# A two-layer hybrid backbone with an expert-choice MoE: gather transposes sorted by shape, a context scatter on 128 rows, and the final norm's sums between the last scatters

## The edit

Four edits. `gather` works on two groups at a time: four transposes of latent rows (128 rows) into banks 6 and 7, then, in the first layer, four of context rows (64 rows), where before the two kinds alternated. In the first layer the second half of the next pair's gather stands behind the third down product, not behind the sixth, and ScalarE's copies move likewise. The first layer's last context scatter contracts over 128 partitions; the added 64 rows of `yc` are zeros and of `slot_c` are -1, which matches no position. In the second layer the final norm's sum over block k follows scatter k + 2 of the last pair, and only the last two stand behind all scatters.

```diff
+            def final_sum(k):
+                pe.wait_ge(sig["fin_sq"], k + 1)
+                pe.matmul(ps[:, 0, :], cst("ones_d"), ex[:, k % 2, 0:LAT], start=k == 0,
+                          stop=k == KD - 1).then_inc(sig["fin_mm"], 1)
...
-                    for g in groups:
-
-                        pe.wait_ge(sig["e_xev", l], cnt * 4 + max(g - 1, 0))
-                        for y in range(2):
-                            d0 = P * (2 * g + y)
-                            mm = pe.transpose(ps[:, 6 + g % 2, XW * y:XW * y + P], xt[:, d0:d0 + P], cst("ident"))
-                            if both:
-                                mm = pe.transpose(ps[:, 6 + g % 2, XW * y + P:XW * y + 192], xc[0:64, d0:d0 + P],
-                                                  cst("ident", 64)[:, 0:64])
-                        mm.then_inc(sig["e_xmm", l], 1)
+                    for g0 in groups[::2]:
+
+                        pe.wait_ge(sig["e_xev", l], cnt * 4 + g0)
+                        for y in range(4):
+                            d0, bank, c0 = P * (2 * g0 + y), 6 + y // 2, XW * (y % 2)
+                            mm = pe.transpose(ps[:, bank, c0:c0 + P], xt[:, d0:d0 + P], cst("ident"))
+                        for y in range(4 if both else 0):
+                            d0, bank, c0 = P * (2 * g0 + y), 6 + y // 2, XW * (y % 2) + P
+                            mm = pe.transpose(ps[:, bank, c0:c0 + 64], xc[0:64, d0:d0 + P], cst("ident", 64)[:, 0:64])
+                        mm.then_inc(sig["e_xmm", l], 2)
...
-                                if dn == 3 and pair + 1 < PAIRS and not both:
+                                if dn == 3 and pair + 1 < PAIRS:
                                     gather(1 - buf, pair + 1, range(2, 4))
...
-                        if pair + 1 < PAIRS and both:
-                            gather(1 - buf, pair + 1, range(2, 4))
...
                             pe.matmul(ps[:, 6 + dt % 2, :], yl[:, P * dt:P * dt + P], s_lat, start=True,
                                       stop=True).then_inc(sig["e_sc", l], 1)
+                            if pair + 1 == PAIRS and dt >= 2:
+                                final_sum(dt - 2)
...
-                        pe.matmul(ps[:, 2 + 2 * (dt % 2), 0:CTX], yc[0:64, P * dt:P * dt + P], s_ctx[0:64, :], start=True, stop=True)
+                        pe.matmul(ps[:, 2 + 2 * (dt % 2), 0:CTX], yc[:, P * dt:P * dt + P], s_ctx, start=True, stop=True)
...
-            for k in range(KD):
-                pe.wait_ge(sig["fin_sq"], k + 1)
-                pe.matmul(ps[:, 0, :], cst("ones_d"), ex[:, k % 2, 0:LAT], start=k == 0,
-                          stop=k == KD - 1).then_inc(sig["fin_mm"], 1)
+            for k in (KD - 2, KD - 1):
+                final_sum(k)
...
-                        if more and not both:
+                        if more:
                             take_gather(1 - half_p, pp * 2 + half_p + 1, range(2, 4))
                         for i in range(NI):
                             take_y(1, i)
-                        if more and both:
-                            take_gather(1 - half_p, pp * 2 + half_p + 1, range(2, 4))
...
+                    dve.memset(slot_c[64:P, :], -1.0)
...
-                            dve.tensor_scalar(s_ctx[0:64, :], iota_of[0][0:64, 0:CTX], slot_c[0:64, PAIRS - 1:PAIRS], None,
+                            dve.memset(yc[64:P, :], 0.0)
+                            dve.tensor_scalar(s_ctx, iota_of[0][:, 0:CTX], slot_c[:, PAIRS - 1:PAIRS], None,
                                               ALU.is_equal).then_inc(sig["e_s", l], 1)
```

## What the kernel has to compute

```python
def expert_choice_ffn(h, w_router, w_gate, w_up, w_down):
    B, N, D = h.shape
    cap = EC_CAPACITY_FACTOR * N // N_EXPERTS
    aff = softmax_f32(jnp.einsum('bnd,de->bne', h, w_router))
    g, idx = lax.top_k(jnp.swapaxes(aff, 1, 2), cap)
    bi = jnp.arange(B)[:, None, None]
    xe = h[bi, idx]
    a = jnp.einsum('becd,edf->becf', xe, w_gate)
    up = jnp.einsum('becd,edf->becf', xe, w_up)
    y = jnp.einsum('becf,efd->becd', jax.nn.silu(a) * up, w_down)
    y = y * g[..., None].astype(y.dtype)
    return jnp.zeros_like(h).at[bi, idx].add(y)
...
        h = h + g2 * expert_choice_ffn(u, w_router[l], w_gate[l], w_up[l], w_down[l])
        if need_ctx:
...
            hc = hc + g2c * expert_choice_ffn(uc, w_router[l], w_gate[l], w_up[l], w_down[l])
    return rms_norm(h, final_g)
```

## The kernel as it stood

| | |
|---|---|
| median of 3 runs | 2129.32 us (2129.12 to 2131.73) |
| the profiled execution's own time | 2135.05 us |
| its span in the profile | 2133.2 us |
| busy share PE / PEld / DVE / ACT / POOL | 92% / 58% / 32% / 24% / 16% |
| granted TensorE clock, mean | 0.972 |
| chain that ended last | PE 70%, DMA 12%, DVE 6%, issue 4% |
| bytes moved | 525.46 MB, 246 GB/s over the span |

### One profiled run, no edit

The page is one execution under the profiler, slowest core; times in us unless marked ns, Lnnn a source line. Parts: engine busy times, 40 slices in busy tenths (PEclk is TensorE's granted clock), DMA queues, the critical chain, the costliest instruction groups (busy, mean ns, idle before and its releaser), DMA issues.

```text
span 2133.2 us, 40679 instructions
## 1 busy us (share of the span) xinstructions
PE 1953.7 (92%) x18156; PEld 1235.5 (58%) x18156; DVE 686.1 (32%) x1327; ACT 509.1 (24%) x1118; POOL 344.1 (16%) x200
## 2 busy tenths in 40 slices
PE   6999989989879999999999899989894999988896
PEld 4656657755445665666666556557642666655553
DVE  3085367762520000000001525368735111111113
ACT  3001246640402111211121311236612111110012
POOL 0004037730000111001100005037700000000000
PEclk9999989999989999999999999989997999999999
DMA  9431110071499999999997312110045999999994
GB/s 400 177 130 40 40 40 2 2 276 80 179 369 421 406 401 405 399 390 385 391 356 301 135 63 74 40 40 2 1 158 212 374 427 426 427 427 426 428 427 175
DMA packets 43738, 525.46 MB, mean 246 GB/s; under 512 B 5232, under 2 KB 5232, under 8 KB 13488
## 3 DMA queue, kind: packets, MB, share of 16 engines
q1 hardware_dynamic: 35136, 492.21, 56.2%
q0 software_dynamic: 6992, 25.43, 3.7%
q10 hardware_dynamic: 1440, 5.24, 0.6%
HBM read 506.88 MB, written 15.99 MB: 245 GB/s over the span
## 4 chain that ended last, share of the span: by engine, by line
PE 70%; DMA 12%; DVE 6%; issue 4%; PEld 3%; ACT 3%; POOL 2%; SPq 0%; ACTq 0%; DVEq 0%; PEldq 0%; POOLq 0%
PE ps L881 16%; PE ps L576 11%; PE ps L875 8%; PE ps L887 8%; PE ps L754 6%; PE ps L594 4%; DMA ring<-in_w_exp 4%; DMA arena<-in_w_exp 4%; PE ps L697 4%; DMA ring<-in_w_mod 2%; PE ps L715 2%; PE ps L998 2%; POOL arena L1737 2%; PE ps L731 2%; DMA u<-in_w_exp 2%
## 5 line engine op out<-in xcount | busy, mean ns | idle before, releaser
L576 PE MATMUL ps<-u,ring 128*128 128x512 f32 (+1 forms) x800 | 277.2, 507 | 0.0
L1737 POOL TENSOR_SCALAR arena<-arena,rsum 128x768 f32<-128x768 f32 (+3 forms) x120 | 216.5, 1819 | 289.0 <-DVE rsum L1534 240.3
L576 PEld LDWEIGHTS ps<-u,ring 128*128 128x128 f32 x800 | 151.9, 190 | 124.2 <-issue 116.1
L1662 DVE SCALAR_TENSOR_TENSOR arena<-arena,ps 128x512 f32<-128x512 f32 x40 | 27.4, 685 | 555.1 <-ACT arena L1223 555.1
L881 PE MATMUL ps<-ring,arena 128*32 128x256 f32 x3200 | 188.0, 387 | 5.5 <-ACT arena L1205 4.2
L875 PE MATMUL ps<-ring,arena 128*64 128x256 f32 x1408 | 159.8, 383 | 15.4 <-DMA ring<-in_w_exp 8.9
L875 PE MATMUL ps<-arena 128*64 128x256 f32 x1344 | 151.1, 380 | 14.6 <-DMA arena<-in_w_exp 10.8
L1147 ACT ACTIVATE arena<-arena,negmax 128x768 f32<-128x768 f32 (+3 forms) x160 | 129.8, 812 | 110.4 <-DVE arena L1514 90.1
L881 PEld LDWEIGHTS ps<-ring,arena 128*32 128x32 f32 x3200 | 115.3, 112 | 66.8 <-issue 6.6
L875 PEld LDWEIGHTS ps<-ring,arena 128*64 128x64 f32 x1408 | 104.0, 138 | 69.2 <-DMA ring<-in_w_exp 16.0
L697 PE MATMUL ps<-arena 64*128 64x256 f32 (+4 forms) x576 | 115.6, 508 | 27.3 <-DVE arena L1514 16.0
(11 more groups left out here) (201 smaller groups left out, 2303.5 us busy)
## 6 DMA issues: line engine op xcount, KB each, us to landing
ring<-in_w_exp SPq DMA_DIRECT2D x94, 2048.0 KB, 22.4
arena<-in_w_exp SPq DMA_DIRECT2D x78, 2048.0 KB, 34.4
ring<-in_w_mod SPq DMA_DIRECT2D x20, 2048.0 KB, 7.6
u<-in_w_exp SPq DMA_DIRECT2D x20, 2048.0 KB, 22.7
ring<-in_w_in SPq DMA_DIRECT2D x10, 2048.0 KB, 13.0
ring<-in_w_out SPq DMA_DIRECT2D x4, 2048.0 KB, 8.7
arena<-in_w_mod SPq DMA_DIRECT2D x4, 2048.0 KB
u_rows<-arena ACTq DMA_DIRECT2D x10, 512.0 KB, 3.1
```

The costliest lines, as they stand in the source:

```text
L576: mm = pe.matmul(ps[:, bb, 0:n], w[:, k, P * ct:P * ct + P], u[:, k, t0:t0 + n], start=k == 0, stop=k == KD - 1)
L1737: pool.tensor_scalar(e0, e0, rsum[:, c0:c0 + 1], None, ALU.mult).then_inc(s["p_norm"], 1)
```

## Expected

TensorE was taken to set the pace in the first layer's expert stage; savings of 12.8, 4.2, 2.5 and 1.5 us made 21 us, less about 1 us for the weights' queue: from 2129.3 to 2109 us, range 2102 to 2119.

## Measured

About level: a run takes 0.44% less time than it did.

| | before | changed |
|---|---|---|
| median (lowest to highest) | 2131.73 us (2129.12 to 2136.64) | 2122.42 us (2119.77 to 2126.81) |
| span of the profiled execution | 2133.2 us | 2118.0 us |

The ratio is 0.9956, with a 95% interval of 0.9945 to 0.9967: the kernel became 9.4 us faster (7 to 12 us), where the forecast had come to 20 us (2109 us, from the 2129.3 us that stood for the kernel before at that time).

A forecast was written before the change was run, and what follows sets the result against it.

The forecast's parts named there:

- time taken off TensorE in this stage comes off the whole: First layer's expert stage: TensorE sets the pace, hardly waiting on weights, so its savings, 21 us, shorten the whole kernel.
- Sorting by shape: First layer's gathers: transposes sorted by shape save 0.8 us per half gather, 16 halves, 12.8 us.
- Moving the second half: First layer's pair ends: the second half gather's copies hide behind three products, so 4.2 us of waiting go.
- The scatters and the final sums: Last context scatter on 128 rows saves 3.2 us, 2.5 counted; interleaved final scatters and sums save about 1.5 us.
- The strongest way to a slower time: Earlier gather: TensorE waits for ScalarE's first-half copies, 4 us in each of seven pairs, 28 us, giving 2136 us; slower 0.04.

## Review

### Why the prediction was wrong

The direction was right, and the time was outside the range: 9.4 us were gained where 20 us were forecast. The main cause of the gain is shorter work on TensorE in the first layer's expert pairs: seven of them take 469.4 us instead of 487.1 us. The main cause of the shortfall is the last pair. TensorE comes earlier to its fills (transposes of rows that the earlier pairs added up in DRAM), and those rows are not yet back. That costs 7.0 us there, and the sorted loop costs another 2.3 us at the start of the second layer.

1. **The step that failed: that time taken off TensorE in this stage comes off the whole.** The forecast checked that TensorE does not wait for weights and took it for the only chain. (Its 385 to 405 GB/s for the queues left out slices of the stage at 421 and 356 GB/s; nothing turned on that.) A second chain runs beside it, and the sum had no term for it. The seventh pair's results are added to DRAM rows by four transfers, and then all rows are read back for the last pair's fills. From the first add to the read it takes 32.8 us before (1101.64 to 1134.47) and 32.9 us changed (1082.19 to 1115.08); the read itself takes 25.9 and 29.0 us. None of that became shorter. TensorE's own way from that first add to the first fill took 61.3 us before and the rows took 58.7 us, so 2.7 us were to spare. With the change TensorE's way is 57.4 us long (1082.19 to 1139.63, without the wait), and the rows took 61.9 us. The wait is 4.5 us, and the granted clock is at 0.50 for 6.8 us, from the last 1.6 us of the wait on, which costs 2.4 us more. That no wait for the rows stood in the profile before did not mean that they had time to spare.

   That the late rows cost this time is shown, not argued. With the last four adds left out the changed kernel is 19.6 us faster than before (ratio 0.9908, 0.9891 to 0.9924), close to the forecast, while the same cut in the kernel before changes nothing (1.0003, 0.9991 to 1.0014). With nothing left out, but the first fills one product later, it is 14.3 us faster (0.9933, 0.9918 to 0.9948), and the wait is 0.96 us.

   Both sides closed the gap: 3.9 us came off TensorE's way, and the rows took 3.2 us longer, nearly all of it in the read. With the move alone TensorE's way was as short as in the changed kernel (57.4 us), and yet the rows came 1.2 us ahead of it, as the read took 24.6 us. Why the read took 29.0 us with both edits no run shows.

   The adds follow one another for a reason. The Trainium skill, page "DMA: Bandwidth & Descriptors", section "Rules for kernel authors", says that an accumulating transfer must wait for an earlier one's semaphore where both touch the same bytes, or additions are lost. The trace agrees with such a chain: the second add of latent rows is issued 11.2 us after the first and that of context rows 11.4 us after its first.

2. **Sorting by shape, 0.8 us per half gather: right in size, and only half of it counted by itself.** Half a gather fell from 1.79 to 0.98 us. The Trainium skill, page "TensorEngine Tiling (Array Packing)", section "Key Properties", says that a change of tiling mode drains TensorE; the trace agrees with a cost at each change of rows, as the same transposes and the scatter steps (1.68 to 1.39 us) became shorter when neighbours had the same rows. But with sorting alone the kernel gained 6.0 us (0.9972, 0.9962 to 0.9982) and not 12.8 us. At the end of a pair the transposes lay beside ScalarE's copies, 1.53 and 0.87 us in a row, and these ended the wait: it grew from 0.7 to 1.57 us as the transposes shrank. And at the second layer's first gather sorting costs 2.3 us, for which the sum had no term: there the second half follows the first at once, waits 0.81 us for its copies, and a stretch at half clock lasts 30.7 us instead of 27.3 us. Four traces with the sorted loop show it, and four without do not.

3. **Moving the second half, 4.2 us of waiting: the wait went, and another came.** (The row that was read held six of the seven waits; all seven make 4.8 us.) At the pair's end TensorE now waits 0.49 us for its own last product before it releases the weights. With the move alone pairs took 68.4 to 69.6 us, no less than before, and the kernel gained 2.6 us (0.9988, 0.9978 to 0.9998). What it gained lies in the clock: stretches of 3.4 us at 0.50 behind three of the seven pair ends of the profile before (1.6 us a pair) are not there in any of the four traces with the move. The forecast did not look at the clock by window, so this part of the gain was luck. Sorting and moving need each other: the two together bring a pair from 68.9 to 67.1 us at full clock, 1.8 us where 2.2 were forecast, and the missing clock stretches make 5.1 us more in this pair of traces.

4. **The scatters and the final sums: 2.5 and 1.5 us forecast.** Both edits without the others gave 2.6 us together (0.9988, 0.9979 to 0.9998). By the traces the changed kernel's scatters gave 2.4 us, and the final sums 1.0 us: the 32 passes take 14.4 us where 13.6 were counted on.

5. **The strongest way to a slower time did not happen in the pairs.** It was that TensorE waits for ScalarE's copies of a gather's first half when the second half comes earlier. In the pairs it did not: at 1076.44 us the second half follows the third product at once. The danger was sought at the place of the edit; the same wait stood at the second layer's first gather (0.81 us), and the larger loss in the last pair.

What stays open: why the read was slower with both edits, and 2.0 us between the changed kernel and the one without the last adds, which appear in the second layer's attention, at a stretch of half clock whose length differs from trace to trace whatever the gather is. The traces here do not tie it to the change.

### What to carry to other kernels

When an engine that sets the pace gets faster, list what it meets later that does not get faster with it: a chain of transfers that starts from its results and returns to it has a slack, and a profile in which nobody waits for it does not say how large that is. Work it out from the issue of the transfers, their landing and the first use; here it was 2.7 us of 61.3 us. And transposes that lay beside another engine's copies gained nothing here by being shorter; they had to be moved first. A loop that serves several places has to be looked at in each: the one that was faster in the pairs was slower at the start of the second layer.

### What the runs showed of the hardware

Short waits of TensorE were followed by stretches at the lower of its two clock levels (granted 0.50, that is 1.2 of 2.4 GHz). After a half gather and a wait of 0.7 to 1.6 us at a pair's end one of 3.4 us followed in eight of 28 cases, at about 1.6 us each; in the wait of 4.5 us one of 6.8 us began. After the 0.49 us of the moved kernels none followed. Reading six blocks of 512 KB back from DRAM, among the weights, took 23.7 to 29.0 us from issue to the last landing in the six kernels that issue it behind the adds, while the queues moved 349 to 390 GB/s in all. Without the adds it was issued earlier, beside 414 and 418 GB/s, and took 43.0 and 40.5 us.
